# Inverse of a 64-token triangular matrix in a gated delta rule: four 64x64 array quarters in turn, the head pairs half a level apart, two key scalings on GpSimd

**Profile.** One profiled execution on the slowest core, in us unless ns is written; L12 is line 12 of the kernel. 1 busy time (PEld: TensorE's weight loads), 2 busy tenths in 40 slices (PEclk: granted clock), 3 DMA queues, 4 the chain that ended last, 5 costly groups with the idle time before them and its releaser, 6 DMA issues.

```text
span 1478.5 us, 19967 instructions
## 1 busy us (share of the span) xinstructions
PE 1443.0 (98%) x7914; PEld 1150.4 (78%) x7914; DVE 812.0 (55%) x1383; ACT 604.6 (41%) x1091; POOL 139.1 (9%) x116
## 2 busy tenths in 40 slices
PE   7999999999999999999999999999999999999997
PEld 6776677787878888888876777787778888888886
DVE  3544455557475343443467767655664763664463
ACT  4544445543253242322335755314443432332234
POOL 0001100002200000000012010420020110110012
PEclk9999999999999999999999999999999999999999
DMA  6222222213213223222223212100232332222221
GB/s 248 75 93 72 72 71 72 71 44 120 93 43 129 100 92 108 86 100 100 95 101 123 97 63 71 58 31 16 73 113 82 103 112 88 100 99 102 82 66 66
DMA packets 39692, 130.46 MB, mean 88 GB/s; under 512 B 4528, under 2 KB 4912, under 8 KB 39600
## 3 DMA queue, kind: packets, MB, share of 16 engines
q1 hardware_dynamic: 39600, 129.19, 25.0%
HBM read 124.98 MB, written 4.19 MB: 87 GB/s over the span
## 4 chain that ended last, share of the span: by engine, by line
PE 88%; DVE 5%; ACT 3%; issue 2%; POOL 1%; DMA 1%; SPq 0%; POOLq 0%; DVEq 0%; ACTq 0%
PE bank L1218 85%; PE bank L1221 3%; ACT Fm L1608 2%; DVE Fm L1939 1%; DVE Fm L2038 1%; DVE Wlo L1939 1%; ACT Whi L1608 1%; POOL Fm L2520 1%; DMA Wraw<-in_w_in_dram 0%; DVE Fm L1947 0%; DMA Fm<-in_relb_dram 0%; DVE sm L1943 0%; POOL Xf L2520 0%; DVE Fm L1943 0%; DVE sm L1947 0%
## 5 line engine op out<-in xcount | busy, mean ns | idle before, releaser
L1218 PE MATMUL bank<-Rm,Whi 128*128 128x512 f32 x2816 | 874.0, 391 | 5.5 <-DVE Rm L1947 3.6
L1218 PEld LDWEIGHTS bank<-Rm,Whi 128*128 128x128 f32 x2816 | 531.1, 189 | 117.0 <-DVE Rm L1947 5.4
L1218 PE MATMUL bank<-Rm,Wlo 128*128 128x512 f32 x1408 | 566.0, 402 | 12.4 <-DVE Rm L1939 8.4
L1939 DVE TENSOR_TENSOR Wlo<-Wraw,Whi 128x1024 fp32r<-128x1024 f32 (+1 forms) x224 | 283.9, 1271 | 177.5 <-ACT Whi L1608 176.9
L1218 PEld LDWEIGHTS bank<-Rm,Wlo 128*128 128x128 f32 x1408 | 265.6, 189 | 75.9 <-issue 20.3
L1608 ACT ACTIVATE Whi<-Wraw 128x1024 fp32r<-128x1024 f32 (+1 forms) x224 | 232.3, 1041 | 212.1 <-PE bank L1218 204.6
L1218 PE MATMUL bank<-Xr,Whi 128*128 128x512 f32 x736 | 226.8, 389 | 0.0
L2520 POOL TENSOR_TENSOR Fm<-Fm 128x512 f32<-128x512 f32 (+1 forms) x94 | 125.2, 1340 | 846.1 <-ACT Fm L1608 485.0
L1218 PEld LDWEIGHTS bank<-Xr,Whi 128*128 128x128 f32 x736 | 138.2, 188 | 28.6
L1608 ACT ACTIVATE Fm<-bank 128x512 f32<-128x512 f32 (+4 forms) x200 | 92.8, 483 | 152.1 <-PE bank L1218 104.0
L1218 PE MATMUL bank<-Xr,Wlo 128*128 128x512 f32 x368 | 143.3, 389 | 0.0
(11 more groups left out here) (100 smaller groups left out, 733.3 us busy)
## 6 DMA issues: line engine op xcount, KB each, us to landing
Wraw<-in_w_in_dram SPq DMA_DIRECT2D x68, 512.0 KB, 3.2
Wraw<-in_w_ff_dram SPq DMA_DIRECT2D x64, 512.0 KB, 3.2
Wraw<-in_w_up_dram SPq DMA_DIRECT2D x44, 512.0 KB, 3.2
Wraw<-in_w_o_dram SPq DMA_DIRECT2D x16, 512.0 KB, 3.3
Wraw<-in_w_down_dram SPq DMA_DIRECT2D x16, 512.0 KB, 3.2
Wraw<-in_w_ab_dram SPq DMA_DIRECT2D x8, 512.0 KB, 3.2
Wraw<-in_w_down_end_dram SPq DMA_DIRECT2D x8, 384.0 KB, 2.9
Fm<-in_x_dram SPq DMA_DIRECT2D x8, 256.0 KB, 6.6
```

Source lines behind the costliest of these rows:

```text
L1218: return e.matmul(o, l, r, start=first, stop=last)
L1939: return e.tensor_tensor(o, x, y, op)
```

**Timings so far.**

| | before |
|---|---|
| time, median of 3 | 1481.84 us (1480.68 to 1483.44) |
| the profiled execution's own time | 1480.5 us |
| its span | 1478.5 us |
| TensorE matmuls busy | 1443.0 us (98%) |
| TensorE weight loads busy | 1150.4 us (78%) |
| VectorE busy | 812.0 us (55%) |
| ScalarE busy | 604.6 us (41%) |
| GpSimd busy | 139.1 us (9%) |
| TensorE in the chain that ended last | 88% of the span |
| granted TensorE clock | 0.997 |

**Task.**

```python
gc = jnp.cumsum(chunk_sc(g), axis=-1)
kk = jnp.einsum('nbhtd,nbhjd->nbhtj', kc, kc)
lmat = dec_strict * kk * bc[..., None, :]
gam = jnp.exp(gc)[..., None]
rhs = jnp.concatenate([vc, gam * kc], axis=-1)
sol = lax.linalg.triangular_solve(lmat, rhs, left_side=True, lower=True, unit_diagonal=True)
u_v, w_k = sol[..., :Dv], sol[..., Dv:]
...
k_end = kc * (jnp.exp(gc[..., -1:] - gc) * bc)[..., None]
...
u = uv - jnp.einsum('bhck,bhkv->bhcv', wk, state)
o = jnp.einsum('bhck,bhkv->bhcv', qd, state) + jnp.einsum('bhcj,bhjv->bhcv', at, u)
state = ge[..., None, None] * state + jnp.einsum('bhck,bhcv->bhkv', ke, u)
```

**Change tried.** Three things change. The squares of a pair are taken in the order `quarters`: for each column block, both heads of partition half 0 and then both heads of half 1. The even head's results land on their own half, those of the odd head on the other half, so that four matmuls in a row use the four 64x64 quarters of the array. What reads the odd head's results (ScalarE after `inv0` and `inva`, VectorE after `invb`) takes them in two instructions of 64 partitions instead of one of 128, from half 1-r to half r. Second, the pieces are cut anew: pair 0's `invb` and pair 1's `inva` of a level share a piece, then pair 1's `invb` and pair 0's `inva` of the next level. Third, `decayk` (two 128x512 multiplications for each head, which scale the keys) moves from VectorE to GpSimd.

```diff
--- before.py
+++ after.py
@@ -523,14 +523,16 @@
     def gdn_inverse():
 
         for n in range(1, 6):
-            for p in range(2):
-                do("inva", p, n)
+            if n > 1:
+                do("invb", 1, n - 1)
+            do("inva", 0, n)
+            yield
+            do("invb", 0, n)
+            do("inva", 1, n)
             if n < 5:
                 do("decayk", n - 1)
             yield
-            for p in range(2):
-                do("invb", p, n)
-            yield
+        do("invb", 1, 5)
         for p in range(2):
             do("solve", p)
             do("solvek", p)
@@ -670,8 +672,11 @@
     },
     "v_delta": {
         "decay0": ("gt",), "decay2": ("decayed",), "lower": ("lt", "attn", "qd"),
-        "invb": ("x_0", "x_1"), "decayk": ("gkt", "ke"), "solved": ("wk",), "scan1": ("u",),
+        "invb": ("x_0", "x_1"), "solved": ("wk",), "scan1": ("u",),
         ("scan1", 9): (), "scan2": ("state",),
+    },
+    "g_delta": {
+        "decayk": ("gkt", "ke"),
     },
     "a_delta": {
         "decay2": ("dec", "eg"), "inv0": ("x0_0", "x0_1"), "inva": ("n1_0", "n1_1"), "solved": ("uv_0", "uv_1"), "scan1": ("o",),
@@ -932,6 +937,11 @@
 
         def squares(p):
             return [(2 * p + m, t, m ^ r) for r in range(2) for t in range(4) for m in range(2)]
+
+
+
+        def quarters(p):
+            return [(2 * p + m, t, r, half(r ^ m)) for t in range(4) for r in range(2) for m in range(2)]
 
 
         def decay_mask(h):
@@ -1493,8 +1503,8 @@
                     for h in (2 * p, 2 * p + 1):
                         w.wait_ge(SG["xt_first"], at("lower", h))
                         bank_free("inv0", h)
-                    for h, t, r in squares(p):
-                        m = mm(bank("inv0", h)[half(r), square(t)], inverse(h)[half(r), square(t)], ident[half(r), half(r)])
+                    for h, t, r, to in quarters(p):
+                        m = mm(bank("inv0", h)[to, square(t)], inverse(h)[half(r), square(t)], ident[half(r), half(r)])
                     m.then_inc(SG["p_delta"], 1)
 
                 elif what == "inva":
@@ -1507,8 +1517,8 @@
                         else:
                             w.wait_ge(*sig(f"x_{m}", "invb", p, n - 1))
                         bank_free("inva", h, n)
-                    for h, t, r in squares(p):
-                        m = mm(bank("inva", h, n)[half(r), square(t)], F(level_home(h, n))[half(r), square(t)],
+                    for h, t, r, to in quarters(p):
+                        m = mm(bank("inva", h, n)[to, square(t)], F(level_home(h, n))[half(r), square(t)],
                                inverse(h)[half(r), XN][:, square(t)])
                     m.then_inc(SG["p_delta"], 1)
 
@@ -1517,12 +1527,12 @@
                     for m in range(2):
                         w.wait_ge(*sig(f"n1_{m}", "inva", p, n))
                         bank_free("invb", 2 * p + m, n)
-                    for h, t, r in squares(p):
-                        m = mm(bank("invb", h, n)[half(r), square(t)], G(3 * h + 2)[half(r), square(t)],
+                    for h, t, r, to in quarters(p):
+                        m = mm(bank("invb", h, n)[to, square(t)], G(3 * h + 2)[half(r), square(t)],
                                inverse(h)[half(r), square(t)])
                     if n < 5:
-                        for h, t, r in squares(p):
-                            m = mm(bank("invb", h, n)[half(r), XN][:, square(t)], inverse(h)[half(r), square(t)],
+                        for h, t, r, to in quarters(p):
+                            m = mm(bank("invb", h, n)[to, XN][:, square(t)], inverse(h)[half(r), square(t)],
                                    G(3 * h + 2)[half(r), square(t)])
                     m.then_inc(SG["p_delta"], 1)
 
@@ -1849,14 +1859,20 @@
                 elif what == "inv0":
                     p, = i
                     w.wait_ge(*sig("inv0", "inv0", p))
-                    for h in (2 * p, 2 * p + 1):
-                        act(inverse(h)[:, XN], bank("inv0", h)[:, 0:256]).then_inc(SG["a_delta"], 1)
+                    act(inverse(2 * p)[:, XN], bank("inv0", 2 * p)[:, 0:256]).then_inc(SG["a_delta"], 1)
+                    for r in range(2):
+                        x = act(inverse(2 * p + 1)[half(r), XN], bank("inv0", 2 * p + 1)[half(1 - r), 0:256])
+                    x.then_inc(SG["a_delta"], 1)
 
                 elif what == "inva":
                     p, n = i
                     w.wait_ge(*sig("inva", "inva", p, n))
-                    for h in (2 * p, 2 * p + 1):
-                        act(G(3 * h + 2)[:, 0:256], bank("inva", h, n)[:, 0:256], scale=-1.0).then_inc(SG["a_delta"], 1)
+                    h = 2 * p
+                    act(G(3 * h + 2)[:, 0:256], bank("inva", h, n)[:, 0:256], scale=-1.0).then_inc(SG["a_delta"], 1)
+                    h = 2 * p + 1
+                    for r in range(2):
+                        x = act(G(3 * h + 2)[half(r), 0:256], bank("inva", h, n)[half(1 - r), 0:256], scale=-1.0)
+                    x.then_inc(SG["a_delta"], 1)
 
                 elif what == "solved":
                     p, = i
@@ -2365,20 +2381,13 @@
                     if n == 1:
                         for m in range(2):
                             w.wait_ge(*sig(f"x0_{m}", "inv0", p))
-                    for h in (2 * p, 2 * p + 1):
-                        x = inverse(h) if n < 5 else inverse(h)[:, XT]
-                        b = bank("invb", h, n) if n < 5 else bank("invb", h, n)[:, XT]
-                        tt(x, x, b, ALU.add).then_inc(SG["v_delta"], 1)
-
-                elif what == "decayk":
-                    h, = i
-                    k = by_tile(F(KTM + h))
-                    w.wait_ge(*sig("gam", "gates2", 5))
-                    w.wait_ge(SG["turned_k"], at("turnk", h))
-                    tt(by_tile(G(3 * h)), k, each_column(small("gam", 4 * h, 4)), ALU.mult).then_inc(SG["v_delta"], 1)
-                    w.wait_ge(*sig("kend", "gates2", 6))
-                    w.wait_ge(*sig("gkt", "decayk", h))
-                    tt(k, k, each_column(small("kend", 4 * h, 4)), ALU.mult).then_inc(SG["v_delta"], 1)
+                    cols = slice(0, 512) if n < 5 else XT
+                    x, b = inverse(2 * p)[:, cols], bank("invb", 2 * p, n)[:, cols]
+                    tt(x, x, b, ALU.add).then_inc(SG["v_delta"], 1)
+                    x, b = inverse(2 * p + 1)[:, cols], bank("invb", 2 * p + 1, n)[:, cols]
+                    for r in range(2):
+                        y = tt(x[half(r), :], x[half(r), :], b[half(1 - r), :], ALU.add)
+                    y.then_inc(SG["v_delta"], 1)
 
                 elif what == "solved":
                     p, = i
@@ -2580,6 +2589,16 @@
                     h, = i
                     w.wait_ge(*sig("qd", "lower", h))
                     level(h, 1)
+
+                elif what == "decayk":
+                    h, = i
+                    k = by_tile(F(KTM + h))
+                    w.wait_ge(*sig("gam", "gates2", 5))
+                    w.wait_ge(SG["turned_k"], at("turnk", h))
+                    tt(by_tile(G(3 * h)), k, each_column(small("gam", 4 * h, 4)), ALU.mult).then_inc(SG["g_delta"], 1)
+                    w.wait_ge(*sig("kend", "gates2", 6))
+                    w.wait_ge(*sig("gkt", "decayk", h))
+                    tt(k, k, each_column(small("kend", 4 * h, 4)), ALU.mult).then_inc(SG["g_delta"], 1)
 
                 elif what == "inva" and i[1] < 5:
                     p, n = i
```

**Predicted.** The prediction took TensorE to set the pace, its squares limited by weight loads in single file. With 0 us from the quarters and about +2.5 us of new waits it gave 1484.0 us, between 1476.5 and 1488.0.

**After the run.** About level: a run takes 0.44% less time than it did.

| | before | after |
|---|---|---|
| median of the timed runs | 1480.76 us (8 runs) | 1475.13 us (8 runs) |
| ratio to before, 95% interval | | 0.9956 [0.9945, 0.9967] |
| span of the profiled execution | 1478.5 us | 1474.2 us |

The account below looks back on a forecast made before the run.

Parts of the forecast that it names:

- weight loads in single file limit the pace, so four quarters bring 0 us: TensorE's squares: pace follows weight width, more quarters don't shorten the loads, so 0 us from 896 records of five levels.
- waits between an `inva` and its `invb`: Single-step gaps of 0.84 us: ScalarE needs three instructions, so TensorE waits about 0.4 us at some seven, about +2.5 us.
- nobody waits for the VectorE time that the keys' move frees: TensorE sets the pace; removing eight key scalings (about 0.88 us each) from VectorE frees unneeded time; GpSimd has room.
- three additions that "still fit": VectorE's three additions of 0.68 us were to fit behind the other pair's 3 us.
- The other side: Squares: loads of different quarters overlap, about 19 ns a record, 9 us saved, 3 lost to waits, 1476 us; faster: 0.20.

**Why the prediction was wrong.**

The forecast was 1484.0 us with a range of 1476.5 to 1488.0 us: nothing from the quarters and 2.5 us lost to new waits. The kernel takes 1475.13 us and is 0.44% faster [0.33%, 0.55%].

**Main cause.** The squares of the inverse run twice as fast, because each 64x64 quarter of the array works by itself. Within one quarter a float32 record starts every 58 ns. Two diagonal quarters in turn give 29 ns a record, four give 15. A run of 64 records went from 2.08 to 1.16 us, and 960 records (32 squares of `inv0` and 448 of the levels, two records each) won 13.6 us, of which about 8.2 were given back to waits and gaps. With everything of the change but the quarters the kernel took 1481.71 us, 0.9998 of the time before [0.9986, 1.0011]: the whole gain hangs on them.

**The step that failed: "weight loads in single file limit the pace, so four quarters bring 0 us".** It was read from averages. Squares with 64-column weights took 29 ns a record and solvek, with weights of 128 columns and the same 64 moving columns, 56 ns, and twice the width at twice the time looked like one path that all loads share. The starts of the single records say something else: solvek's go 7, 105, 7, 105 ns, two halves side by side, each with a record every 112 ns. Taken one row half after the other, the same 32 records took 3.39 us instead of 2.00. The product kk, with weights of 64 columns over all 128 rows in alternating column halves, starts 7, 51, 7, 52 ns apart. So the average of 56 was 112 divided by two, and that of 29 was 58 divided by two. An average over records can't tell one shared path from several that each take their time. Once the starts show several, the average times the number of tiles in use is each tile's own period, and 58 ns over four quarters is 14.6, which is what was measured. Weights of 128 columns do make a record of their tile slower (112 against 58 ns at 64 moving columns); that part of the reading stands, its cause is open. It isn't the whole, though, and a row of the kernel before says so: the product solve, with weights of 64 columns and 128 moving columns on two diagonal quarters in turn, took (1.96 - 0.28) / 31 = 54 ns a record, nearly the 56 of solvek:

```profile
997.31 1.96 PE L1218 MATMUL bank<-Fm,Xf 64*64 64x128 f32 x32
```

So the pace follows the moving columns as well as the weights' width, and the comparison with solvek alone couldn't single out the weight loads.

The Trainium skill, page "TensorEngine Tiling (Array Packing)", section "Key Properties", says that different tiles can execute weight loads and matmuls in parallel. By that rule the squares would gain, and the trace agrees: 58, 29 and 15 ns for one, two and four tiles. The Trainium skill's page "TensorE: Matmul & The Clock Gate", section "Part 3: Packing small matmuls — row/col tiling", says that a weight load overlaps with running matmuls only when the row group differs. By that, column halves over the same rows would not help; here kk's column halves start 7 ns apart, and two quarters on the same rows ran as fast as two on a diagonal (96 records in 2.19 and 2.23 us, with the same squares in other orders). The measurement decides.

**The step that held: waits between an `inva` and its `invb`.** The forecast said about 0.4 us at some seven gaps, since ScalarE has three evictions for a pair and only one panel step to hide them in. (Of the odd head's squares two evictions of 64 partitions take what was one of 128.) The profile shows seven waits of 0.47 to 0.50 us, 3.4 us of idle time. They need the half evictions: with the new pieces alone, and whole evictions, no such wait shows and the kernel took 1481.02 us, 1.0002 of before; with the half evictions and the squares in slower orders the waits stay at 0.46 to 0.50 us. The cost was real, but a fourth of the gain it was set against.

**The step that held only at the old pace: nobody waits for the VectorE time that the keys' move frees.** At 29 ns a record that is so: moving the keys to GpSimd together with the new pieces changed nothing (0.9998). At 15 ns VectorE is close behind TensorE. With only the keys put back on VectorE the kernel took 1477.78 us, 0.9978 [0.9966, 0.9991] against 0.9956 for the full change: half of the gain gone, with two waits of 0.82 and 0.69 us for VectorE in the profile. With only the old pieces put back it took 1478.16 us, 0.9982: both pairs' additions, three of 0.69 us for each, then come at once, and the second pair's `inva` waits 1.44 us in every level after the first. The new pieces are thus no gain of their own, nor are they with the keys' move (the keys' move alone was not run); with the quarters, both are needed for the whole gain. The forecast's three additions that "still fit" did: with all parts together no `inva` waits for VectorE.

**The other side.** The strongest way in which the forecast could fail was put at 9 us saved by overlap, 3 us taken back by waits, and 1476 us. Its mechanism, overlap between the quarters and waits against it, is what happened. That its total comes near is luck, as both of its terms were too small. 13.6 us were saved in the squares, since a record fell to 15 ns and not to the 19 put there. 8.2 were given back: 3.9 at ScalarE's evictions, 0.5 at the second `inv0`, whose start GpSimd sets, and 3.8 in gaps inside runs of squares (2.4 us idle, and slower starts beside them), a term that stood nowhere in the forecast. That leaves 5.4 us in place of 6, and 1475.1 us in the end.

**What stays open: the gaps inside runs of squares.** They come with four quarters in turn, and the profile gives no releaser for them ("issue"). In the full change they are 0.38, 0.18 and 1.85 us long, and with the keys on VectorE 0.22, 0.46 and 1.58 us, before the very same three records, which stand 127 and 125 matmul records apart. That is one instruction transfer's worth: the trace has 63 of them, 16 KB each, for 7914 matmul records, one for every 126. At 15 ns these are used up in 1.9 us. The transfer before the longest gap began 0.4 us before it:

```profile
DMA packets 1, 0.02 MB, mean 20 GB/s; under 512 B 0, under 2 KB 0, under 8 KB 0
...
q8 instruction: 1, 0.02, 6.8%
```

(view of the DMA from 976.4 to 977.2 us). All six gaps end 1.2 to 1.5 us after the last such transfer has landed, and with the same squares in other orders, at 21 to 38 ns a record, none of the three is there. All this points to TensorE outrunning its instructions; no run changed their supply, so it is argued and not shown. The Trainium skill, page "Runtime: NRT & Kernel Launch", section "Instruction fetch mechanics", has instructions fetched in 16 KiB blocks of 256, and calls the cost of crossing a block mostly hidden. The trace agrees on the size of a transfer; that the cost is hidden holds in the kernel before, where no run of squares has a gap, and doesn't fit the gaps here.

**What stays open: the clock.** In the profiled executions TensorE ran at half clock (1.2 GHz) for 6.8 us of the inverse without the new pieces, and for 3.4 us with the keys on VectorE and with the quarters alone, after idle gaps of 1.44, 1.58 and 1.44 us; the full change had none of it there despite a gap of 1.85 us. An estimate: the half-clock stretch of 3.4 us at 366 us in the kernel before cost 1.6 us. Taken off at that rate, the stretches of 56.0, 53.8 and 54.4 us become 52.8, 52.2 and 52.8, against 51.1 for the full change. So half to two thirds of what these three kernels lose against it in their profiles may be the clock, and the waits for VectorE the rest. Whether those waits bring the clock down is open as well.

**What to carry to other kernels.**

Before calling small matmuls limited by a shared path, look at the starts of single records. An average alone can't tell a shared path from several tiles side by side; if two tiles' records start together (7 ns apart here) and then leave a long pause, each tile has a period of its own, and more tiles in turn can help. Then look at once at what the faster TensorE waits for: here 13.6 us were won and 8.2 given back, and without moving VectorE's side work away and spreading its additions over two pieces only 1.8 us were left. Changes that are worth nothing without the main one (1.0002 for the new pieces, 0.9998 for them and the keys' move) can be worth more than half of the gain together with it.

**What the runs showed of the hardware.**

- A 64x64 quarter takes a float32 record with 64 moving columns every 58 ns; one, two and four quarters in turn give 58, 29 and 15 ns. Which two quarters makes no difference (96 records in 2.23, 2.19 and 2.18 us for a diagonal, a shared row half and a shared column half). A change of the result bank doesn't change the 58 ns.
- The overlap reaches past the order of the program's groups: with eight records to a quarter before the next one, 96 records took 3.80 us and not 96 x 58 ns = 5.6 us, as by the distances the next quarter's records start 4 to 6 ns beside those of the last.
- A 64x128 tile with 64 moving columns takes 112 ns a record, and the two row halves run side by side. A 64x64 quarter with 128 moving columns is about as slow: two in turn gave 54 ns a record, 42 and 67 ns apart.
- ScalarE's eviction of 64 partitions costs as much as one of 128: 379 and 385 ns for 256 columns; VectorE's addition of 64 partitions likewise, 686 and 684 ns for 512 columns. Turning one instruction into two halves thus doubled its cost. These are the groups by form of the kernel after, 957 to 990 us:

```profile
L1955 DVE TENSOR_TENSOR Xf<-Xf,bank 64x512 f32<-64x512 f32 x16 | 11.0, 686 | 0.4
...
L1618 ACT ACTIVATE Xf<-bank 64x256 f32<-64x256 f32 x20 | 7.6, 379 | 0.4
...
L1955 DVE TENSOR_TENSOR Xf<-Xf,bank 128x512 f32<-128x512 f32 x8 | 5.5, 684 | 11.4 <-PE bank L1228 11.4
...
L1618 ACT ACTIVATE Xf<-bank 128x256 f32<-128x256 f32 x10 | 3.9, 385 | 17.3 <-PE bank L1228 17.3
```
